# Latent attention: values of all heads from one weight unit as 512-column products

## The diff under test

All value weights form one unit `uv` ahead of the heads' units, whose width falls from 1280 to 1024 columns. `latent_values(t)` makes the values of all eight heads for 128 tokens as 12 products of 512 columns; it runs once ahead of the sum of squares `lat_ss` and once behind it. ScalarE copies them out of PSUM unscaled into `xn` and scales them in place when the factors are there. `mla_head` is left with queries and keys.

```diff
+    vs = ukv.rearrange("p c (h two n) -> p c h two n", h=HEADS, two=2)
+    add(("uv", 0), 2 * D, *[(c * D, HEADS, MLA_V, MLA_V, vs[:, c, :, 1, :]) for c in range(2)])
     for h in range(HEADS):
...
-        add(("uh", h), 3 * 256 + 2 * 256,
+        add(("uh", h), 3 * 256 + 2 * P,
...
-            (224, 3, 32, 256, uq[:, :, c + 128:c + 160]), (768, 2, 256, 256, ukv[:, :, k:k + 256]))
+            (224, 3, 32, 256, uq[:, :, c + 128:c + 160]), (768, 2, P, P, ukv[:, :, k:k + P]))
...
-                 v=lambda kt, h=h: mla_buf(h, 3)[:, kt * P:(kt + 1) * P])
+                 v=lambda kt, h=h: xn[:, kt, h * P:(h + 1) * P])
...  TensorE
+            def latent_values(t):
+                u = names["uv", 0]
+                take(u)
+                wh, wl = (flat(w, u).rearrange("p (c n) -> p c n", n=D) for w in (w_hi, w_lo))
+                for n in range(2):
+                    b = ((2, 3), (5, 6))[t][n]
+                    begin(("v", t, n), b)
+                    for c in range(2):
+                        pe.wait_ge(*rk(c))
+                        a = [v[:, 3 + c, t * P:(t + 1) * P] for v in H]
+                        ins = three(banks[b][:, :], a, (wh[:, c, n * PANEL:(n + 1) * PANEL], wl[:, c, n * PANEL:(n + 1) * PANEL]), u, c == 0, c == 1)
...
+            latent_values(0)
             begin("lat_ss", 4)
...
             end("lat_ss", ins)
+            latent_values(1)
...
-                features("", banks[b + 1][:, 0:S], u, 2, 256, 768, kv2, rk, True)
-                wh, wl = (flat(w, u)[:, 768:1280].rearrange("p (c n) -> p c n", n=256) for w in (w_hi, w_lo))
-                for t in range(T):
-                    for c in range(2):
-                        a = [v[:, 3 + c, t * P:(t + 1) * P] for v in H]
-                        ins = three(banks[b + 1][:, S + t * P:S + (t + 1) * P], a, (wh[:, c, P:2 * P], wl[:, c, P:2 * P]), u, c == 0, c == 1)
+                ins = features("", banks[b + 1][:, 0:S], u, 2, P, 768, kv2, rk, True)
...  ScalarE
+            def latent_values(t):
+                for n in range(2):
+                    ps = condition(act, ("v", t, n))
+                    nc.scalar.copy(xn[:, t, n * PANEL:(n + 1) * PANEL], ps[:, :]).then_inc(read_of(("v", t, n))[0], 1)
+                    own.last = read_of(("v", t, n))
+
+            latent_values(0)
             chains[0] += 1
             act.wait_ge(var_ready, chains[0])
...
             own.sig(nc.scalar.copy(krope, ps[:, 0:S]), krope_ready)
...
-                for t in range(T):
-                    own.sig(nc.scalar.activation(mla_buf(h, 3)[:, t * P:(t + 1) * P], ps[:, S + t * P:S + (t + 1) * P], ACT.Copy,
-                                                 scale=rs("latv", t)), v_ready)
...
+            latent_values(1)
+            used(U["uv", 0])
+            used(U["uh", 0])
+            act.wait_ge(v_scales, 1)
+            own.settle()
+            for t in range(T):
+                own.sig(nc.scalar.activation(xn[:, t, :], xn[:, t, :], ACT.Copy, scale=rs("latv", t)), v_ready)
+            used(U["uh", 1])
...  VectorE, mla_qk
                 ps = condition(dve, ("kv", h))
-                if h > 0:
-                    dve.wait_ge(v_ready, 2 * h + 2)
                 own.sig(V.tensor_tensor(mla_buf(h, 2), ps[:, 0:S], k_scale, ALU.mult), q_ready)
```

More of the change, by code:

```diff
@@ L961, in _ @@
             rk, rq = chunks_ready(base), chunks_ready(base + 2)
+            def latent_values(t):
[9 more added lines that the diff above has]
+                        ins = three(banks[b][:, :], a, (wh[:, c, n * PANEL:(n + 1) * PANEL], wl[:, c, n * PANEL:(n + 1) * PANEL]), u, c == 0, c == 1)
+                    if t == 0 or n == 0:
+                        end(("v", t, n), ins)
+                if t == 1:
+                    ins.then_inc(units_used, 1)
+                    end_with_unit(("v", 1, 1), u)
+            latent_values(0)
             begin("lat_ss", 4)
@@ L977, in value_scales @@
             def value_scales():
-                begin("v_scales", 6)
+                begin("v_scales", 7)
                 pe.wait_ge(lat_scales, 1)
                 for t in range(T):
-                    ins = pe.matmul(banks[6][:, t:t + 1], k_scale[:, t * P:(t + 1) * P], ident[:, 0:1], start=True, stop=True)
+                    ins = pe.matmul(banks[7][:, t:t + 1], k_scale[:, t * P:(t + 1) * P], ident[:, 0:1], start=True, stop=True)
                 end("v_scales", ins, (v_scales, 1))
@@ L995, in mla_head @@
                 kv2 = [v[:, 3:5, :] for v in H]
-                features("", banks[b + 1][:, 0:S], u, 2, 256, 768, kv2, rk, True)
-                wh, wl = (flat(w, u)[:, 768:1280].rearrange("p (c n) -> p c n", n=256) for w in (w_hi, w_lo))
-                for t in range(T):
-                    for c in range(2):
-                        a = [v[:, 3 + c, t * P:(t + 1) * P] for v in H]
-                        ins = three(banks[b + 1][:, S + t * P:S + (t + 1) * P], a, (wh[:, c, P:2 * P], wl[:, c, P:2 * P]), u, c == 0, c == 1)
+                ins = features("", banks[b + 1][:, 0:S], u, 2, P, 768, kv2, rk, True)
                 ins.then_inc(units_used, 1)
-                end_with_unit(("kv", h), u, [(v_ready, 2 * h + 2), (q_ready, 2 * h + 2)])
+                end_with_unit(("kv", h), u, (q_ready, 2 * h + 2))
             def deep(ks, before, ready, extra={}):
@@ L1013, in deep @@
                         pe.wait_ge(probsT_ready, k["turn"])
-                        pe.wait_ge(v_ready, 2 * k["h"] + 2)
+                        pe.wait_ge(v_ready, T)
                         values_T(k, ("Y", k["g"]), k["pt"], k["v"])
@@ L1686, in _, with deep @@
             own.sig(nc.scalar.copy(krope, ps[:, 0:S]), krope_ready)
[L1688 to L1692, removed]
-                for t in range(T):
-                    own.sig(nc.scalar.activation(mla_buf(h, 3)[:, t * P:(t + 1) * P], ps[:, S + t * P:S + (t + 1) * P], ACT.Copy,
-                                                 scale=rs("latv", t)), v_ready)
-            def deep(ks, units_at, inputs, dst):
+            latent_values(1)
[6 more added lines that the diff above has]
+            used(U["uh", 1])
+            def deep(ks, units_at, dst):
                 for i in range(len(ks) + 3):
@@ L1706, in deep @@
                         exps(ks[i])
[L1707 to L1713, removed]
+            deep(heads_of("mla"), {**{h - 2: ("uh", h) for h in range(2, HEADS)}, 8: ("omla", 0, 0), 10: ("omla", 1, 0)}, xT_hi)
             def cross(i, before):
```

## The program it belongs to

```python
def mla_mixer(h, cos, sin, w_dkv, g_q, g_kv, w_uq, w_ukv, w_o):
    lat = h @ w_dkv                                   # 1024 -> 384 + 256 + 64
    c_q = rmsnorm_2(lat[..., :384], g_q)
    c_kv = rmsnorm_2(lat[..., 384:640], g_kv)
    q = (c_q @ w_uq).reshape(B, S, 8, 128 + 64)
    kv = (c_kv @ w_ukv).reshape(B, S, 8, 128 + 128)   # per head: keys, then values
    ...
    v = kv[..., 128:]
    o = blocked_causal_softmax_attn(q, k, v, (128 + 64) ** -0.5)
    return o.reshape(B, S, 1024) @ w_o
```

## The kernel as it stood

| | before |
|---|---|
| median of 3 runs | 993.27 us (992.15 to 995.34) |
| profiled execution, its time | 993.32 us |
| profiled execution, its span | 991.5 us |
| TensorE busy (mean granted clock 0.992) | 965.5 us, 97% |
| VectorE busy | 644.2 us, 65% |
| ScalarE busy | 546.2 us, 55% |
| chain of waits: share of TensorE | 87% |
| rounding of weights, ScalarE L1333, 1024 columns | 1026 ns, mean |
| low part of weights, VectorE L1844, 1024 columns | 1192 ns, mean |

### One profiled run, no edit

How to read it: one execution, slowest core, us unless ns; L and a number is a source line. 1 busy time by engine, 2 the same in 40 slices (tenths; PEclk the granted TensorE clock), 3 DMA queues, 4 the chain that set the end, 5 groups by cost and what they waited for, 6 DMA issues and landing times.

```text
span 991.5 us, 15055 instructions
## 1 busy us (share of the span) xinstructions
PE 965.5 (97%) x5788; PEld 847.3 (85%) x5788; DVE 644.2 (65%) x1258; ACT 546.2 (55%) x1045; POOL 35.3 (4%) x83
## 2 busy tenths in 40 slices
PE   8899999999899999999999999999999999999997
PEld 7788888888778999889888888899898899888885
DVE  5858664777575777377665566567863867555564
ACT  6566674657574656365544444455663756444442
POOL 4001000002020000000000000000000000000000
PEclk9999999999899999999999999999999999999999
DMA  9786323554324454435556566575436345656551
GB/s 294 228 171 128 128 86 128 173 185 153 123 80 108 122 154 139 130 125 155 185 184 199 176 207 217 166 206 167 138 95 202 129 128 179 204 174 206 174 190 43
DMA packets 114163, 158.09 MB, mean 159 GB/s; under 512 B 13782, under 2 KB 55084, under 8 KB 114092
## 3 DMA queue, kind: packets, MB, share of 16 engines
q1 hardware_dynamic: 113656, 156.56, 51.3%
q10 hardware_dynamic: 436, 0.56, 0.2%
HBM read 156.06 MB, written 1.05 MB: 158 GB/s over the span
## 4 chain that ended last, share of the span: by engine, by line
PE 87%; DVE 6%; ACT 4%; issue 2%; DMA 0%; SPq 0%; DVEq 0%; ACTq 0%
PE bank L479 21%; PE bank L481 21%; PE bank L480 21%; PE bank L1136 9%; PE bank L1137 5%; PE bank L633 2%; DVE w_lo L1844 2%; PE bank L646 2%; PE bank L658 1%; PE bank L533 1%; DVE xT L1901 1%; ACT w_hi L1333 1%; ACT pb L1496 1%; ACT xT L1378 1%; PE bank L624 1%
## 5 line engine op out<-in xcount | busy, mean ns | idle before, releaser
L1844 DVE TENSOR_TENSOR w_lo<-raw,w_hi 128x1024 fp32r<-128x1024 f32 (+2 forms) x292 | 335.0, 1192 | 152.7 <-ACT w_hi L1333 152.3
L1333 ACT CAST w_hi<-raw 128x1024 fp32r<-128x1024 f32 (+2 forms) x292 | 283.1, 1026 | 129.0 <-DMA raw<-in_mlp_w_in 73.6
L479 PE MATMUL bank<-w_hi,xT 128*128 128x512 f32 (+1 forms) x432 | 163.1, 378 | 4.5 <-issue 3.7
L481 PE MATMUL bank<-w_hi,xT 128*128 128x512 f32 (+1 forms) x432 | 159.2, 368 | 0.0
L480 PE MATMUL bank<-w_lo,xT 128*128 128x512 f32 (+1 forms) x432 | 158.9, 368 | 0.0
L479 PE MATMUL bank<-w_hi,hT_hi 128*128 128x512 f32 (+2 forms) x384 | 143.9, 375 | 0.0
L481 PE MATMUL bank<-w_hi,hT_lo 128*128 128x512 f32 (+2 forms) x384 | 142.7, 371 | 0.0
L480 PE MATMUL bank<-w_lo,hT_hi 128*128 128x512 f32 (+2 forms) x384 | 142.5, 371 | 0.0
L1136 PE MATMUL bank<-xT,w_hi 128*128 128x512 f32 x384 | 136.0, 398 | 0.0
L479 PE MATMUL bank<-xT,w_hi 128*128 128x256 f32 x400 | 115.8, 290 | 0.3 <-DVE w_lo L1844 0.3
L481 PE MATMUL bank<-xT,w_lo 128*128 128x256 f32 x400 | 113.5, 284 | 0.0
(11 more groups left out here) (251 smaller groups left out, 1279.9 us busy)
## 6 DMA issues: line engine op xcount, KB each, us to landing
raw<-in_mlp_w_in SPq DMA_DIRECT2D x32, 1024.0 KB, 5.3
raw<-in_mlp_w_out SPq DMA_DIRECT2D x32, 1024.0 KB, 5.1
raw<-in_w_in_ab SPq DMA_DIRECT2D x13, 1024.0 KB, 10.2
raw<-in_w_in_cd SPq DMA_DIRECT2D x13, 1024.0 KB, 5.1
raw<-in_xa_w_kv SPq DMA_DIRECT2D x8, 1024.0 KB, 5.2
raw<-in_sb_w_qkv SPq DMA_DIRECT2D x16, 512.0 KB, 4.9
raw<-in_w_out_ab SPq DMA_DIRECT2D x4, 1024.0 KB, 5.2
raw<-in_w_out_cd SPq DMA_DIRECT2D x4, 1024.0 KB, 5.1
```

Source lines behind the costliest of these rows:

```text
L479: pe.matmul(o, wh, ih, start=start, stop=False, skip_group_check=True)
L481: return pe.matmul(o, wl, ih, start=False, stop=stop, skip_group_check=True)
L1333: nc.scalar.copy(w_hi[:, u % SLOTS, a], raw[:, u % SLOTS, a]).then_inc(hi_ready, 1)
L1844: V.tensor_tensor(w_lo[:, u % SLOTS, a], raw[:, u % SLOTS, a], w_hi[:, u % SLOTS, a].bitcast(F32), ALU.subtract).then_inc(lo_ready, 1)
```

## Expected

TensorE was taken to bound the kernel over the heads, busy 50.59 of 51.50 us. 5.2 plus 0.5, less 1 and less 0.4, gave about 4.3 us saved: 989.0 us, between 986.5 and 991.8.

## On the chip

New time over old: 0.9957, so close to no change.

The kernel went from 993.52 us to 989.29 us (medians of nine runs each). The ratio is 0.9957, with a 95% interval of 0.9942 to 0.9972, so about 4.3 us faster, between 2.8 and 5.8. The profiled execution took 988.11 us, with a span of 986.3 us.

What follows compares the result with a forecast made beforehand.

Steps and rivals of the forecast that it cites:

- 5.2 us saved in products: Value products on TensorE: 96 narrow ones at 0.111 us take 10.7 us, 24 wide ones at 0.227 take 5.4.
- 0.5 us of a wait filled: TensorE's wait for the latent's squares: the first half of the new value products fills about half a microsecond.
- 1 us lost at the start of the pipeline over the heads: Scores of head 1: TensorE waits about 1 us, as ScalarE scales both halves (some 2.1 us) before rounding VectorE's next unit.
- 0.4 us lost where VectorE splits the output weights: Later steps: VectorE needs 5.3 us where it splits 2048-column output units, against steps of 5.2; a few tenths come back.
- The last two terms: Losses of about 1 us at head 1's scores and 0.4 us in later steps where VectorE splits output weights.
- the two distances: Starts of value products in a row on TensorE: 0.111 us apart for narrow ones, 0.227 us for wide ones.
- A fall from about 6.5 to 5.2 us a step: Later steps of the pipeline over the heads get shorter; VectorE needs some 4.5 us in them.
- The strongest way to the other side: VectorE sets the shorter step: 1 us more in each of six, start's wait doubled, ending at 995 us; no own chance.
- The step: Pipeline start: ScalarE's scaling of both halves, some 2.1 us ahead of rounding, costs about 1 us at head 1's scores.

## Afterwards

### Why the prediction was right

The forecast was 989.0 us and the time 989.29 us, from a sum of four terms: 5.2 us saved in products, 0.5 us of a wait filled, 1 us lost at the start of the pipeline over the heads, 0.4 us lost where VectorE splits the output weights. The sizes held: 5.19, 0.56, 1.15 and 0.40 us measured. The last two terms had part of their mechanism wrong, as told below. That the times agree to 0.3 us is luck besides, since the gain is known only to lie between 2.8 and 5.8 us. The terms are read on TensorE in the stretch in which the two kernels differ, from the row scales of the latent norm to those of the next norm: 96.69 us before the change and 92.47 after.

**The cause.** TensorE's matmuls set the pace in this stage, busy for 50.59 of 51.50 us before the change, and the change cuts what the value products cost there: 96 of 128 columns that start 0.111 us apart (10.7 us) become 24 of 512 that start 0.227 us apart (5.4 us). With the products cut back to 128 columns and everything else of the change kept, the kernel took 994.71 us, 1.0008 of the kernel before (0.9996 to 1.002), and the changed stretch grew from 92.47 to 97.66 us. So the width of the products is the gain, 5.19 us, and the rest of the change together costs 0.97 us.

**What a product costs.** The prediction took the two distances from the trace and did not ask what sets them. With the width of the value products varied alone, the starts lay 0.111 us apart at 64 and at 128 columns, 0.12 at 256 and 0.227 at 512. Per column of output a product of 128 pays 0.87 ns and one of 256 or 512 about 0.45. So there is a floor of 0.111 us that doesn't depend on the moving columns. That it is the load of the 128 stationary columns ahead of each product is argued, since no run changed the stationary side. The Trainium skill, "TensorE: Matmul & The Clock Gate", section "LDWEIGHTS (loading the stationary operand)", gives a load of the stationary operand as its columns divided by 1.2 in ns, 107 ns for 128 columns; the floor of 0.111 us measured here agrees with it. Its section "Back-to-back issue gap" gives some 216 ns for an isolated gap at 512 columns, near the 0.227 us here, and 81 and 131 ns for streams of loads and matmuls at 128 and 512 columns; this kernel's streams of fp32r products measured 111 and 227 ns, and the measurement decides.

**The wait that was filled.** Half a microsecond was forecast. TensorE had waited 0.56 us ahead of the latent's sum of squares, and with the first twelve value products there it is busy for 11.82 of 11.82 us. This held.

**The steps of the pipeline.** A fall from about 6.5 to 5.2 us a step was forecast. The three full steps, up to the scores of head 6, went from 6.51 to 5.17 us, the two ahead of them from 5.53 to 4.29 and from 5.85 to 4.52. (The query and key features in a step are 24 products of 256 columns, 18 for the query and 6 for the key.) The strongest way to the other side was that VectorE would set the shorter step, 1 us more in each of six steps with the start's wait doubled; by these terms it would have ended at 996 us and not at the 995 given. It did not come: from the scores of head 1 to those of head 6 TensorE is busy without a gap, although VectorE is now busy for 21.33 of 24.33 us. In these steps it has little left to give in another change of this kind.

**The loss at the start: size right, cause half right.** The step said that ScalarE's scaling in place, ahead of the rounding of head 4's unit, would make TensorE wait about 1 us at the scores of head 1. The loss was 0.77 us there and another 0.38 us ahead of head 2's products, 1.15 us together, and the second wait was not foreseen. The step named one cause where there are two, ScalarE's list and VectorE's. With the scaling cut to one column the wait stayed at 0.77 us, since VectorE, which waits for the value factors first, then has the units of heads 2 and 3 to split before it gets to head 4's. With VectorE's split of head 2's unit moved ahead of that wait, the interval from head 0's to head 1's scores stayed at 5.50 us, since now ScalarE's rounding was late. With both moved it fell from 5.49 to 4.43 us, and the stretch from 92.47 to 91.39 us, in one execution each; the nine and ten times of the whole kernels can't show that 1.08 us. The change makes VectorE's list late because the value unit ahead of the heads puts each head's split one call later in it: VectorE split head 2's unit at 343.09 us before the change, long ahead of the factors at 351.14, and now splits it behind them, from 352.02 on. From its timeline before the change:

```profile
343.09 1.55 DVE L1844 TENSOR_TENSOR w_lo<-raw,w_hi 128x640 fp32r<-128x640 f32 x2
351.14 0.16 DVE L2340 COPY rstd<-bank 128x2 f32<-128x2 f32 x1 [1.66 <-PE bank L982]
```

**The loss behind it: size right, place wrong.** A few tenths were forecast in the steps where VectorE splits the output weights, since it would need 5.3 us there against TensorE's 5.2. But the two steps from the scores of head 4 to those of head 6, with such splits in them, took 5.17 and 5.18 us, TensorE had no gap and VectorE was busy for 4.80. The 0.40 us came back later: the way on TensorE from the scores of head 6 to the outputs of head 5, for which it waits, went from 5.74 to 6.13 us. The chain of waits of the changed kernel runs through these instructions there:

```profile
379.30 1.07 ACT w_hi L1350
380.38 2.36 DVE w_lo L1865 x2
382.75 0.60 DVE arena L2352
383.35 0.33 DVE arena L2354
```

ScalarE rounds the first half of an output unit, VectorE splits both halves in 2.36 us, and the queries and keys, logits and probabilities of the last heads come behind them, where TensorE has no head's products left to fill in. That is read from the chain; no run tested it.

### What to carry to other kernels

Where each matmul brings its own stationary operand, look at the distance between starts by width before counting columns: here products of 64 and of 128 columns both cost 0.111 us, 256 cost 0.12, and gathering narrow products into 256 columns gave all but 0.2 us of what 512 gave. A new unit or wait at the head of a list shifts all that stands behind it in that list, on each engine; to find the price of such a start, change the lists one by one and together, as two equally late lists hide each other. When a change is worth half a per cent, measure it between landmarks on the bounding engine too: that stretch repeated within 0.05 us over three kernels with the same products, while the time up to its first landmark varied by 3.5 us. So it told 92.47 from 91.39 us, which ten runs of the whole could not.

### What the hardware showed that was not expected

With the value products cut to 64 columns, 192 of them, the granted clock of TensorE fell to 0.50 (1.2 GHz) at 343.3 us in the one execution of that kernel, though the profile shows the engine busy without a gap, and came back to 1.00 at about 387.6 us, after the products of 256 columns of the first head had begun. The stretch took 129.44 us instead of the 108 or so that it would have taken at full clock, by an estimate from the distances between starts. At the lower clock products of 64 and of 256 columns both started 0.213 us apart. With 96 products of 128 columns in the same places the clock stayed at 1.00. Busy time by window (length, then PE, PEld, DVE, ACT, POOL, clock, DMA):

```profile
331.38:345.77 14.39, 14.39 (x127) 14.39 (x125) 8.39 (x17) 8.32 (x16) 0.00 (x0) 1.00 0.45 110
345.77:359.87 14.10, 14.10 (x115) 13.79 (x114) 7.16 (x14) 4.88 (x10) 0.00 (x0) 1.00 0.30 69
```

Whether the narrow products brought the clock down stays open. In ten executions with 128 columns its mean was never below 0.989, and with 64 columns it was 0.971 in the only one; but one of the 47 executions of the kernel before, on another chip, took 1305.04 us at a mean clock of 0.68, so it can fall without them too.

The Trainium skill, "TensorE: Matmul & The Clock Gate", section "What's actually happening", ties the lower clock to an idle engine; in this trace it fell while matmuls were under way all the time, so a profile full of busy time is no promise of the full clock.
